# A decoder trunk with 12 row buffers instead of 16, and its compression key weights kept in SBUF

**Profile.** The page is one execution under the profiler, slowest core; times in us unless marked ns, Lnnn a source line. Parts: engine busy times, 40 slices in busy tenths (PEclk is TensorE's granted clock), DMA queues, the critical chain, the costliest instruction groups (busy, mean ns, idle before and its releaser), DMA issues.

```text
span 1951.5 us, 19707 instructions
## 1 busy us (share of the span) xinstructions
PE 1620.0 (83%) x5142; PEld 780.7 (40%) x5142; DVE 1350.1 (69%) x3704; ACT 384.7 (20%) x1192; POOL 1146.7 (59%) x1085
## 2 busy tenths in 40 slices
PE   7998689989887868879888678898997787777777
PEld 3544634444444423434435243344443442222222
DVE  1431487868777777867876777786887788677763
ACT  2321111222121121222211112132211112111111
POOL 2000375545666776645675776655665777777773
PEclk9998899889998979989998799999998899999999
DMA  9666799999999999999999999999999999999996
GB/s 323 255 215 231 284 413 411 401 371 366 413 411 402 399 407 413 411 402 385 391 412 410 407 398 411 411 403 411 365 412 413 410 391 398 409 409 409 409 409 258
DMA packets 216040, 744.44 MB, mean 381 GB/s; under 512 B 21896, under 2 KB 38884, under 8 KB 215928
## 3 DMA queue, kind: packets, MB, share of 16 engines
q0 software_dynamic: 147984, 537.42, 69.5%
q1 hardware_dynamic: 67944, 205.75, 27.5%
HBM read 742.04 MB, written 1.05 MB: 381 GB/s over the span
## 4 chain that ended last, share of the span: by engine, by line
PE 38%; DMA 30%; DVE 13%; issue 10%; POOL 6%; ACT 1%; SPq 0%; POOLq 0%; DVEq 0%; ACTq 0%
DMA rows<-in_peer_v_dram,gidx 20%; PE acc L833 14%; PE pmm L556 13%; POOL rows L1149 6%; DMA wring<-in_nsa_w_v_dram 5%; DVE rows L1537 5%; PE pmm L811 4%; PE pmm L592 2%; DMA rows<-in_peer_u_dram,gidx 2%; DMA wring<-in_w_in_dram 2%; DVE x L1563 1%; PE psc L616 1%; PE paux L544 1%; PE ppo L640 1%; DMA wring<-in_peer_w_q_dram 1%
## 5 line engine op out<-in xcount | busy, mean ns | idle before, releaser
L833 PE MATMUL acc<-rows,diag 128*128 128x512 f32 x1568 | 818.8, 650 | 225.8 <-DMA rows<-in_peer_v_dram,gidx 193.2
L1149 POOL DMA_INDIRECT rows<-in_peer_u_dram,gidx x512 | 565.2, 1104 | 407.2 <-issue 148.4
L1149 POOL DMA_INDIRECT rows<-in_peer_v_dram,gidx x512 | 561.9, 1097 | 178.3 <-issue 140.3
L833 PEld LDWEIGHTS acc<-rows,diag 128*128 128x128 f32 x1568 | 293.3, 202 | 656.7 <-DMA rows<-in_peer_v_dram,gidx 349.0
L556 PE MATMUL pmm<-wring,hT 128*128 128x512 f32 x1024 | 498.2, 607 | 8.8 <-DMA wring<-in_w_in_dram 5.4
L1537 DVE CUSTOM_DVE_ANT_0 rows<-rows,hn 128x1024 f32<-128x1024 f32 x388 | 472.5, 1223 | 9.7 <-DMA rows<-in_peer_u_dram,gidx 1.5
L556 PEld LDWEIGHTS pmm<-wring,hT 128*128 128x128 f32 x1024 | 189.3, 196 | 201.6 <-issue 187.9
L1104 ACT ACTIVATE diag<-ident,wv 128x128 f32<-128x128 f32 x392 | 149.0, 393 | 368.8 <-DVE wv L1556 276.7
L1563 DVE SCALAR_TENSOR_TENSOR x<-rows,wv,x 128x1024 f32<-128x1024 f32 x120 | 154.3, 1286 | 36.4 <-DMA rows<-in_peer_v_dram,gidx 36.2
L1537 DVE CUSTOM_DVE_ANT_0 rows<-rows,pmm 128x1024 f32<-128x1024 f32 x124 | 150.1, 1219 | 36.9 <-DMA rows<-in_peer_u_dram,gidx 35.2
L811 PE MATMUL pmm<-hT,wring 128*128 128x128 f32 x1024 | 129.2, 286 | 13.0 <-DMA wring<-in_peer_w_q_dram 12.3
(11 more groups left out here) (247 smaller groups left out, 1223.0 us busy)
## 6 DMA issues: line engine op xcount, KB each, us to landing
wring<-in_w_in_dram SPq DMA_DIRECT2D x96, 1024.0 KB, 9.6
wring<-in_peer_w_q_dram SPq DMA_DIRECT2D x32, 1024.0 KB, 10.0
wring<-in_w_in_dram SPq DMA_DIRECT2D x16, 1040.0 KB, 9.3
wring<-in_w_out_dram SPq DMA_DIRECT2D x16, 1024.0 KB, 9.2
wring<-in_nsa_w_k_dram SPq DMA_DIRECT2D x8, 1024.0 KB, 31.2
wring<-in_nsa_w_v_dram SPq DMA_DIRECT2D x8, 1024.0 KB, 36.3
rows<-in_peer_u_dram,gidx POOLq DMA_INDIRECT x512, 11.8
rows<-in_peer_v_dram,gidx POOLq DMA_INDIRECT x512, 12.1
```

The lines of the kernel that those rows point to most:

```text
L833: last = mmul(acc[:, half, :], diag[:, m % NDIAG, :], rows[:, k, 512 * half:512 * half + 512], start=first, stop=True, skip_group_check=True)
L1149: nc.gpsimd.indirect_dma_start(out=rows[:, k, :], out_offset=None, in_=table.rearrange("l e d -> (l e) d"), in_offset=bass.IndirectOffsetO ...
```

**Timings so far.**

| quantity | value |
|---|---|
| time, median of 3 runs | 1956.94 us (1954.2 to 1958.48) |
| time of the profiled execution | 1953.31 us |
| its span | 1951.5 us |
| PE busy | 1620.0 us (83%) |
| DVE busy | 1350.1 us (69%) |
| POOL busy | 1146.7 us (59%) |
| ACT busy | 384.7 us (20%) |
| DMA | 744.44 MB, mean 381 GB/s |
| of these by GpSimd's gathers (q0) | 537.42 MB |
| of these by the other loads (q1) | 205.75 MB |
| chain that ended last | PE 38%, DMA 30%, DVE 13%, issue 10%, POOL 6% |

**Reference program.**

```python
def compress(kv, pe, w1, w2):          # w1: 2048 x 256, one for keys, one for values
    blocks = kv[:, cmp_idx] + pe[None, None, :, None, :]
    flat = jnp.moveaxis(blocks, 3, 2).reshape(B, n_cmp, Hkv, NSA_CMP_BLOCK * dh)
    return jax.nn.gelu(flat @ w1) @ w2
...
for l in range(DEPTH):                 # DEPTH = 2
    h = rms_norm(x, norm1_g[l])
    proj = h @ w_in[l]                 # 1024 x 7184
    ...                                # four mixers
    merged = (gates[:, :, 0] * (o_fox @ w_br_fox[l]) + ...)
    x = x + merged @ w_out[l]
    h2 = rms_norm(x, norm2_g[l])
    x = x + peer_ffn(h2, peer_w_q[l], peer_sub_keys[l], peer_u[l], peer_v[l])

def peer_ffn(x, w_q, sub_keys, u, v):  # u, v: 16384 x 1024
    ...                                # product keys: 16 experts per token and head
    act = jax.nn.gelu(jnp.einsum('td,thkd->thk', xb, u[expert]))
    return jnp.einsum('thk,thkd->td', (g * act), v[expert])
```

**Patch.** There are 12 row buffers (`ROWS`) in place of 16, so a unit's buffer and semaphore are numbered by n modulo 12. U is gathered 5 rows ahead (`LEAD`) instead of 9. The 16 KB of each partition that come free hold `w1k`, all of a layer's `nsa_w1_k`: one load of 2 MB for the two blocks of the layer, issued ahead of the third column group of `w_in`, on a semaphore of its own. The ring then carries 46 loads in a step instead of 48, and only those of `nsa_w1_v` among the compression's.

```diff
+ROWS = 12
-LEAD = 9
+LEAD = 5
-L_SMALL, L_CMP, L_OUT, L_Q = 0, 16, 36, 40
-L_GATE = (12, 21, 26, 31)
-L_BR = (20, 25, 30, 35)
-LOADS = 48
+L_SMALL, L_CMP, L_OUT, L_Q = 0, 16, 34, 38
+L_GATE = (12, 19, 24, 29)
+L_BR = (18, 23, 28, 33)
+LOADS = 46
...
-        rows = sb("rows", [P, TOPK, D])
+        rows = sb("rows", [P, ROWS, D])
+        w1k = sb("w1k", [P, 16, CMP_HID])
...
                     chunk(s, L_SMALL + 4, w_in, D)
+                    if s % NB == 0:
+                        if l:
+                            sp.wait_ge(cmp_used, 2 * NB * l - 1)
+                        sp.dma_start(w1k[:, :, :], nsa_w1_k[l].rearrange("(k p) c -> p k c", p=P)).then_inc(k_landed, 16)
                     chunk(s, L_SMALL + 8, w_in, 2 * D, SLOT_W // 2)
...
-                            for t, v in enumerate((nsa_w1_k, nsa_w1_v)):
-                                for q in range(2):
-                                    n = L_CMP + 2 * t + q
-                                    load(s, n, slot(LOADS * s + n)[:, 0:2048].rearrange("p (k c) -> p k c", k=8),
-                                         v[l].rearrange("(k p) c -> p k c", p=P)[:, 8 * q:8 * q + 8, :])
+                            for q in range(2):
+                                n = L_CMP + q
+                                load(s, n, slot(LOADS * s + n)[:, 0:2048].rearrange("p (k c) -> p k c", k=8),
+                                     nsa_w1_v[l].rearrange("(k p) c -> p k c", p=P)[:, 8 * q:8 * q + 8, :])
...
-                                if k % 8 == 0:
-                                    landed(pe, s, L_CMP + 2 * t + k // 8)
-                                w = slot(LOADS * s + L_CMP + 2 * t + k // 8)[:, 0:2048].rearrange("p (k c) -> p k c", k=8)
+                                if t == 0:
+                                    if k == 0:
+                                        pe.wait_ge(k_landed, 16 * (l + 1))
+                                    w = w1k[:, 8 * (k // 8):8 * (k // 8) + 8, :]
+                                else:
+                                    if k % 8 == 0:
+                                        landed(pe, s, L_CMP + k // 8)
+                                    w = slot(LOADS * s + L_CMP + k // 8)[:, 0:2048].rearrange("p (k c) -> p k c", k=8)
...
-                    pe.wait_ge(row_landed[k], 32 * g + 32)
+                    pe.wait_ge(row_landed[n % ROWS], 32 * (n // ROWS) + 32)
...
-                        out=rows[:, k, :], out_offset=None, in_=table.rearrange("l e d -> (l e) d"),
+                        out=rows[:, n % ROWS, :], out_offset=None, in_=table.rearrange("l e d -> (l e) d"),
...
-                        if n >= TOPK:
-                            sums_wait(pool, n - TOPK)
+                        if n >= ROWS:
+                            sums_wait(pool, n - ROWS)
```

More of the change, by code:

```diff
@@ L315, in hybrid_decoder @@
         masks_done = sem("masks_converted")
-        row_landed = [sem(f"row_landed{i}") for i in range(TOPK)]
+        row_landed = [sem(f"row_landed{i}") for i in range(ROWS)]
+        k_landed = sem("cmp_key_weights_landed")
         w_landed = [sem(f"weights_landed{i}") for i in range(WSLOTS)]
@@ L424, in used_up @@
                 eng.wait_ge(pmm_full, JOBS * s + J_GATE + 4 * L_BR.index(n) + 4)
-            elif n < L_CMP + 3:
-                eng.wait_ge(cmp_used, 3 * s + n - L_CMP + 1)
+            elif n == L_CMP:
+                eng.wait_ge(cmp_used, 2 * s + 2)
             elif n < L_GATE[1]:
@@ L676, in compress @@
                                             start=(k < CG), stop=(k >= 16 - CG), skip_group_check=True)
-                                if k % 8 == 7 and (t, k) != (1, 15):
+                                if (t, k) in ((0, 15), (1, 7)):
                                     last.then_inc(cmp_used, 1)
@@ L829, in weigh @@
                         pe.wait_ge(x_done, g // PH)
-                    pe.wait_ge(row_landed[k], 32 * g + 32)
+                    pe.wait_ge(row_landed[n % ROWS], 32 * (n // ROWS) + 32)
                     pe.wait_ge(diag_done, m + 1)
                     for half in range(2):
-                        last = mmul(acc[:, half, :], diag[:, m % NDIAG, :], rows[:, k, 512 * half:512 * half + 512],
+                        last = mmul(acc[:, half, :], diag[:, m % NDIAG, :], rows[:, n % ROWS, 512 * half:512 * half + 512],
                                     start=first, stop=True, skip_group_check=True)
@@ L1149, in gather @@
                     nc.gpsimd.indirect_dma_start(
-                        out=rows[:, k, :], out_offset=None, in_=table.rearrange("l e d -> (l e) d"),
+                        out=rows[:, n % ROWS, :], out_offset=None, in_=table.rearrange("l e d -> (l e) d"),
                         in_offset=bass.IndirectOffsetOnAxis(ap=gidx[:, g % 2, k:k + 1], axis=0),
-                    ).then_inc(row_landed[k], 16)
+                    ).then_inc(row_landed[n % ROWS], 16)
                 for m in range(-LEAD, TOPK * UNITS):
@@ L1535, in dot @@
                         h = pmm[:, :, :].rearrange("p a c -> p (a c)")
-                    dve.wait_ge(row_landed[k], 32 * g + 16)
-                    V.tensor_tensor_reduce(out=rows[:, k, :], in0=rows[:, k, :], in1=h, scale=1.0,
+                    n = TOPK * g + k
+                    r = n % ROWS
+                    dve.wait_ge(row_landed[r], 32 * (n // ROWS) + 16)
+                    V.tensor_tensor_reduce(out=rows[:, r, :], in0=rows[:, r, :], in1=h, scale=1.0,
                                            scalar=0.0, op0=ALU.mult, op1=ALU.add,
@@ L1561, in weigh @@
                     dve.wait_ge(w_ready, TOPK // GROUP * g + k // GROUP + 1)
-                    dve.wait_ge(row_landed[k], 32 * g + 32)
-                    STT(x[:, b, :], rows[:, k, :], wv[:, g % 2, k:k + 1], x[:, b, :], ALU.mult, ALU.add).then_inc(sums_dve, 1)
+                    dve.wait_ge(row_landed[n % ROWS], 32 * (n // ROWS) + 32)
+                    STT(x[:, b, :], rows[:, n % ROWS, :], wv[:, g % 2, k:k + 1], x[:, b, :], ALU.mult, ALU.add).then_inc(sums_dve, 1)
                     dve.wait_ge(sums_dve, SUMS_DVE[n])
```

**Forecast.** The prediction took memory traffic to set the pace once the expert-row gathers run. Its sum was 1956.9 - 10.5 (key loads gone) - 4 (value weights earlier) + 5 (shorter U lead) = 1947.4 us, predicted 1947, range 1928 to 1968.

**Outcome.** New time over old: 0.9966, so close to no change.

With the change the kernel takes 1948.07 us (median of 16 runs, 1944.83 to 1953.14), against 1956.13 us for the kernel before (16 runs). The ratio is 0.9966, with a 95% interval of 0.9957 to 0.9976: 6.6 us faster by the ratio (0.0034 x 1956), 8.1 us by the two medians.

The account below looks back on a forecast made before the run.

Parts of the forecast that it names:

- three terms: Whole kernel: key loads dropped, minus 10.5 us; value weights landing earlier, minus 4; U's shorter lead, plus 5 net.
- The transfers set the pace, so bytes cost their time: Once expert-row gathers run, memory traffic sets the pace, so bytes taken from the stage cost their transfer time.
- the term of 10.5 us: Four key-weight loads, 4.2 MB, vanish beside running gathers; at about 400 GB/s worth 10.5 us.
- The value weights land earlier, 4 us more: With half of the slow compression-load queue gone, value weights land earlier; estimated 4 us more gained.
- U becomes the nearer wait: U falls from nine rows ahead to five, below V, so VectorE's wait for U becomes the nearer one.
- The shorter lead costs 5 us net: Four rows less in hand, 5 us of transfers each busy-PE stage no longer absorbs; put at 5 us net.
- The other side: Strongest other way: VectorE held by U, queue dry in both attention stages per layer, 1968 us; slower by over 0.2%: 0.29.

**Why the prediction came out right, and which terms of it did not.**

The forecast was 1947 us and faster; the kernel takes 1948.07 us, faster by 0.34%. The main cause is that 4.2 MB no longer move in a kernel that the transfers pace. With the changed kernel fetching the key weights in every block again, into the same store, it takes 1959.25 us, 10.4 us more by the ratios, and nothing else in the kernel differs. The shorter fetch-ahead of U gives back a part: with the row buffers cut to 12 and U 5 ahead, and no bytes saved, the kernel is 3.1 us slower than before (ratio 1.0016, 1.0001 to 1.0030). That the forecast is within 1 us is in part luck: two of its three terms came out at other sizes, and their errors offset each other.

- **The transfers set the pace, so bytes cost their time.** Right. The DMA share in the windows of 240 us from 240 to 1680 us was 1.00 to 1.03 before and is 1.00 to 1.03 after, and the term of 10.5 us measured 10.4 us. The Trainium skill, DMA: Bandwidth & Descriptors, Specifications, gives 435 GB/s as the ceiling of the fabric into SBUF; the 409 to 413 GB/s that the profile shows in its full slices lie below it and agree.
- **The value weights land earlier, 4 us more.** This term failed in its size, not as a mechanism. TensorE's wait for them (20.4 us before) is gone in the trace after, and their landing fell from 36.3 to 30.8 us. That such a wait costs transfers is seen at one place of the trace before: TensorE waits until 395.9 us, GpSimd then starts no gather for 12.2 us, and from 410 to 430 us the transfers run at 327 GB/s in place of 409. But with 16 buffers, where cutting the key loads of the second blocks gave 18.2 us (15 to 22), the part beyond the bytes' 9.9 us is 8 us (5 to 12); and with 12 buffers, where the same cut gave 9 us, it is nothing. The smaller row store alone had already taken the wait down to 9.2 us, with the landing at 30.6 us, which is the likely cause of about half of the difference, the part that falls before PEER's first step closes. The estimate had no working behind its 4 us, and it didn't ask whether the other half of the change takes the same wait.
- **U becomes the nearer wait.** Right. VectorE's wait for U rose from 36.7 to 254.9 us, and TensorE's for V fell from 349.0 and 193.2 to 205.2 and 77.1 us. Most of it costs nothing, since the transfers are full while VectorE waits: with only the row buffers cut to 12 and U 5 ahead, VectorE waits 242.5 us for U, and the kernel is 3.1 us slower.
- **The shorter lead costs 5 us net.** Near with the key loads in place: 3.1 us with 12 buffers, 4.3 us for the lead alone with 16. Beside the cut key loads, as in the change itself, the term is too small: smaller store and shorter lead together cost 12 us by the ratios (8.3 us by the medians, 1946.5 against 1938.22). The reason given was that four rows of U less are in hand. It shows at one place in every trace: the last stage, in which PEER runs alone, takes 327.4 us or more in place of 324.7 or less, and moves 129.7 MB in place of 128.3, since fewer rows were fetched ahead of it. At the start it shows too. Between 200 and 300 us the kernel with only the row part changed moves at 343 GB/s, where a kernel with 16 buffers and U 9 ahead, whose first gather starts within 0.4 us of it, moves at 362; 100 x 19 / 409 is 4.6 us, and four rows of 0.52 MB at 409 GB/s are 5.1 us.
- **The other side: VectorE, held by U, does its other work late, the queue runs dry beside the attention, and the kernel takes 1968 us.** It didn't happen: from 400 to 500 us, TensorE's fullest stretch, the kernel after moves 389 GB/s where the kernel before moved 370. Over the whole span it does leave a little more transfer time unused: the span less its bytes at 409 GB/s is 136.0 us (1945.9 and 740.25 MB) against 131.4 before (1951.5 and 744.44 MB). By these two traces, the 4.6 us are the part given back.

The sum was 9.5 us, the ratio says 6.6. Taken in the order rows first, then keys, the terms are +3.1 and -9.8; keys first, then rows, they are -18.2 and +12. Both make the same end, and neither term belongs to its edit alone. The shared wait for the value weights, gone between 300 and 480 us with either edit alone, is the likely cause of the part of the overlap that falls before PEER's first step closes (714.0 us in the kernel before). The rest lies between the first close and the second: there the kernel with the key loads cut and the smaller row store takes 461.3 us, and the seven others traced take 453.9 to 458.6. The cause of that is open, and so is whether the lead or the number of buffers does it.

Why a smaller row store lets the value weights land sooner isn't settled either: with 16 buffers and U 5 ahead they still took 36.7 us, with 12 buffers 30.6 us. The Trainium skill, DMA: Bandwidth & Descriptors, Queues, rings and completion order, says that each DMA engine takes turns between the queues that have work, a packet at a time. In line with it, loads of 1 MB in rows of 1 KB (the compression's) take some 31 us to land beside the gathers where those in rows of 4 KB (`w_in`'s) take 9.5. But no run changed the size of the rows, and it doesn't explain the difference that the buffers make. One profile was taken of each kernel, and the three with U 9 ahead already differ by up to 2 us between those two closes.

**What to carry to other kernels.**

In a kernel whose DMA share is at its ceiling, price a change first by the bytes it takes away, divided by the rate of the full slices. Then look for a stretch in which the rate dips, and for the wait just ahead of it: such a wait can cost the dip, and two edits that both remove it don't add. When a change pairs a saving with a smaller buffer, measure each half both with and without the other: the smaller row store with its shorter lead cost 3 us in the old kernel and 12 us in the one with the saving. And when stages are compared, compare the bytes moved in them too, since a kernel that fetches less ahead reaches the end of a stage earlier without having gained.

**What was not expected of the hardware.**

With 16 row buffers, cutting four loads of 1 MB to 32 KB gave 18.2 us (15 to 22) where the transfer saved is 9.9 us at 409 GB/s. The loads cut were slow to land beside the gathers (31.2 us for 1 MB), and those behind them landed in a median of 18.2 us instead of 36.3 once they were cut. That their rows of 1 KB, beside gathers in rows of 4 KB, make them slow is likely but not shown, and it isn't all: loads cut to 32 KB still took 20.4 us to land. A wait of 254.9 us on VectorE, on the other hand, cost nearly nothing.
